# Sigmoid projections four ahead, a narrower wait for the last projection, and the last tile in halves

### What is the reference?

```python
h = rms_norm(x, g_norm[l])
proj = h @ w_in[l] + b_in[l]
gates = jax.nn.sigmoid(proj[..., o4:].reshape(B, L, N_BRANCHES, D))
...
y_h = v * x0 * jax.nn.silu(hy_z)            # v: after the long convolution
out_h = y_h @ w_hyena_out[l]
y_p = multiscale_pool_mixer(pl_in, pool_w[l], pool_b[l], pool_scale[l]) * jax.nn.silu(pl_z)
out_p = y_p @ w_pool_out[l]
merged = gates[..., 0, :] * out_h + gates[..., 1, :] * out_p
x = x + merged @ w_out[l]
return rms_norm(x, g_final)
```

### What does the change do?

The sigmoid projections run four ahead of the output projections in place of three. The last projection's wait for all 32 sums in `mg` becomes a wait for the sums of the 512 tokens that its next four tiles read. The last tile's residual, square and scaling are each done in two halves of 512 channels, and its result is stored in two DMAs; the mean square of the first half enters the square root as its bias.

```diff
+        st_half = sem("st_half")
...
@@ sync_program
                 e.wait_ge(o_sc, tc + 1)
-                e.dma_start(out=res_rows(out_d, tc), in_=ot(tc)).then_inc(st_out[tc % 4], 16)
+                if tc < 15:
+                    e.dma_start(out=res_rows(out_d, tc), in_=ot(tc)).then_inc(st_out[tc % 4], 16)
+                else:
+                    e.dma_start(out=res_rows(out_d, 15)[:, 0:512], in_=ot(15)[:, 0:512]).then_inc(st_out[3], 16)
+                    e.wait_ge(o_sc, 17)
+                    e.dma_start(out=res_rows(out_d, 15)[:, 512:1024], in_=ot(15)[:, 512:1024]).then_inc(st_half, 16)
             for k in range(4):
                 e.wait_ge(st_out[k], 64)
+            e.wait_ge(st_half, 16)
...
@@ pe_program
-            for n in range(3):
+            for n in range(4):
                 gate_p(n)
             for n in range(32):
-                if n + 3 < 32:
-                    gate_p(n + 3)
+                if n + 4 < 32:
+                    gate_p(n + 4)
                 out_p(n)
-            for n in range(3):
+            for n in range(4):
                 gate_h(n)
             for n in range(32):
-                if n + 3 < 32:
-                    gate_h(n + 3)
+                if n + 4 < 32:
+                    gate_h(n + 4)
                 out_h(n)
...
             for tc in range(16):
-                if tc == 0:
-                    e.wait_ge(h_mg, 32)
-                if tc >= 4:
+
+                if tc % 4 == 0:
+                    e.wait_ge(h_mg, 29 + tc // 4)
+                if tc < 4:
+                    e.wait_ge(h_tp, 29 + tc)
+                else:
                     e.wait_ge(o_add, tc - 3)
...
@@ act_program
-                e.activation(out=junk5, in_=ot(tc), func=AF.Square, accum_out=ss2_sb[:, tc:tc + 1]).then_inc(o_sq, 1)
-                e.wait_ge(o_sq, tc + 1)
-                e.activation(out=rs2_sb[:, tc:tc + 1], in_=ss2_sb[:, tc:tc + 1], func=AF.Sqrt, bias=epsc[:, 0:1],
-                             scale=1.0 / D).then_inc(o_std, 1)
+                if tc < 15:
...
+                else:
+
+                    e.activation(out=junk5[:, 0:512], in_=ot(15)[:, 0:512], func=AF.Square,
+                                 accum_out=ss_sb[:, 0:1]).then_inc(o_sq, 1)
+                    e.wait_ge(o_sq, 16)
+                    e.activation(out=rs_sb[:, 0:1], in_=ss_sb[:, 0:1], func=AF.Identity, bias=epsc[:, 0:1],
+                                 scale=1.0 / D).then_inc(o_sq, 1)
+                    e.wait_ge(o_add, 17)
+                    e.activation(out=junk5[:, 512:1024], in_=ot(15)[:, 512:1024], func=AF.Square,
+                                 accum_out=ss2_sb[:, 15:16]).then_inc(o_sq, 1)
+                    e.wait_ge(o_sq, 18)
+                    e.activation(out=rs2_sb[:, 15:16], in_=ss2_sb[:, 15:16], func=AF.Sqrt, bias=rs_sb[:, 0:1],
+                                 scale=1.0 / D).then_inc(o_std, 1)
...
@@ dve_program
             def residual(tc):
-                e.wait_ge(o_mm, 2 * tc + 2)
...
+                if tc < 15:
+                    e.wait_ge(o_mm, 2 * tc + 2)
+                    e.tensor_tensor(out=ot(tc), in0=ps[:, 1024 * p:1024 * (p + 1)], in1=xt(tc), op=ALU.add).then_inc(o_add, 1)
+                else:
+                    for half in range(2):
+                        cs = slice(512 * half, 512 * (half + 1))
+                        e.wait_ge(o_mm, 31 + half)
+                        e.tensor_tensor(out=ot(15)[:, cs], in0=bank(6 + half), in1=xt(15)[:, cs], op=ALU.add).then_inc(o_add, 1)
...
-                e.scalar_tensor_tensor(out=ot(tc), in0=ot(tc), scalar=rs2_sb[:, tc:tc + 1], in1=gfb, op0=ALU.mult,
-                                       op1=ALU.mult).then_inc(o_sc, 1)
+                for cs in (slice(0, 1024),) if tc < 15 else (slice(0, 512), slice(512, 1024)):
+                    e.scalar_tensor_tensor(out=ot(tc)[:, cs], in0=ot(tc)[:, cs], scalar=rs2_sb[:, tc:tc + 1], in1=gfb[:, cs],
+                                           op0=ALU.mult, op1=ALU.mult).then_inc(o_sc, 1)
```

More of the change, by code:

```diff
@@ L1140, in act_program @@
                     e.wait_ge(o_sq, tc)
-                e.activation(out=junk5, in_=ot(tc), func=AF.Square, accum_out=ss2_sb[:, tc:tc + 1]).then_inc(o_sq, 1)
-                e.wait_ge(o_sq, tc + 1)
-                e.activation(out=rs2_sb[:, tc:tc + 1], in_=ss2_sb[:, tc:tc + 1], func=AF.Sqrt, bias=epsc[:, 0:1],
-                             scale=1.0 / D).then_inc(o_std, 1)
+                if tc < 15:
+                    e.activation(out=junk5, in_=ot(tc), func=AF.Square, accum_out=ss2_sb[:, tc:tc + 1]).then_inc(o_sq, 1)
+                    e.wait_ge(o_sq, tc + 1)
+                    e.activation(out=rs2_sb[:, tc:tc + 1], in_=ss2_sb[:, tc:tc + 1], func=AF.Sqrt, bias=epsc[:, 0:1],
+                                 scale=1.0 / D).then_inc(o_std, 1)
[10 more added lines that the diff above has]
+                    e.activation(out=rs2_sb[:, 15:16], in_=ss2_sb[:, 15:16], func=AF.Sqrt, bias=rs_sb[:, 0:1],
+                                 scale=1.0 / D).then_inc(o_std, 1)
         def dve_program(e):
@@ L1448, in residual @@
                 p = tc % 4
-                e.tensor_tensor(out=ot(tc), in0=ps[:, 1024 * p:1024 * (p + 1)], in1=xt(tc), op=ALU.add).then_inc(o_add, 1)
+                if tc < 15:
[6 more added lines that the diff above has]
+                        e.tensor_tensor(out=ot(15)[:, cs], in0=bank(6 + half), in1=xt(15)[:, cs], op=ALU.add).then_inc(o_add, 1)
             residual(0)
```

### Where does the old version spend its time?

The page is one execution under the profiler, slowest core; times in us unless marked ns, Lnnn a source line. Parts: engine busy times, 40 slices in busy tenths (PEclk is TensorE's granted clock), DMA queues, the critical chain, the costliest instruction groups (busy, mean ns, idle before and its releaser), DMA issues.

```text
span 1045.9 us, 15742 instructions; the slowest of 8 cores (1039.3 to 1045.9 us)
## 1 busy us (share of the span) xinstructions
PE 961.1 (92%) x5600; PEld 543.8 (52%) x5600; DVE 681.2 (65%) x797; ACT 448.3 (43%) x666; POOL 74.2 (7%) x107
## 2 busy tenths in 40 slices
PE   2598899899999999989989998999999999999997
PEld 0443487644468644457764446865434444444343
DVE  2949779996849996876999684999611212122276
ACT  5856733446742444754244574244212121221243
POOL 3100000000000000000000000000000001343200
PEclk9998999999989999989999998999999999999999
DMA  8901311465211176111146621107692307031097
GB/s 270 228 14 21 60 42 41 127 154 138 41 41 45 38 202 152 59 26 61 41 104 172 143 40 40 43 22 200 156 254 67 68 1 161 1 57 25 23 296 245
DMA packets 34084, 102.50 MB, mean 98 GB/s; under 512 B 3731, under 2 KB 5589, under 8 KB 31960
## 3 DMA queue, kind: packets, MB, share of 16 engines
q1 hardware_dynamic: 20526, 77.40, 23.5%
q0 software_dynamic: 12896, 23.60, 14.3%
q10 hardware_dynamic: 586, 0.50, 0.2%
HBM read 109.35 MB, written 15.73 MB: 120 GB/s over the span
## 4 chain that ended last, share of the span: by engine, by line
PE 61%; DVE 21%; issue 9%; ACT 5%; DMA 3%; DVEq 0%; ACTq 0%; POOLq 0%; SPq 0%
PE ps L468 59%; DVE s_AR L1360 3%; DVE s_AR L1329 3%; DMA s_PW<-yps 2%; DVE s_AR L1352 1%; DVE s_AR L1342 1%; DVE s_AR L1340 1%; DVE s_AR L1321 1%; DVE s_AR L1322 1%; ACT s_AR L937 1%; DVE s_AR L1351 1%; DVE s_AR L1319 1%; DVE s_AR L1320 1%; DMA s_AR<-filt_w 1%; PE ps L479 1%
## 5 line engine op out<-in xcount | busy, mean ns | idle before, releaser
L468 PE MATMUL ps<-s_AR 128*128 128x256 bf16 (+1 forms) x2304 | 356.3, 313 | 14.5 <-ACT s_AR L937 7.0
L468 PEld LDWEIGHTS ps<-s_AR 128*128 128x128 bf16 x2304 | 227.3, 99 | 134.9 <-issue 24.0
L468 PE MATMUL ps<-s_HT,s_AR 128*128 128x512 bf16 x1024 | 234.4, 381 | 3.6 <-DVE s_HT L1213 2.6
L468 PE MATMUL ps<-s_HT,s_PW 128*128 128x512 bf16 x768 | 176.1, 382 | 6.8 <-ACT s_PW L1020 6.8
L468 PEld LDWEIGHTS ps<-s_HT,s_AR 128*128 128x128 bf16 x1024 | 100.6, 98 | 127.1 <-issue 8.5
L1254 DVE SCALAR_TENSOR_TENSOR s_AR<-s_AR,s_cw 128x1536 f32<-128x1536 f32 x96 | 118.9, 1280 | 17.6 <-ACT s_AR L931 10.3
L468 PEld LDWEIGHTS ps<-s_HT,s_PW 128*128 128x128 bf16 x768 | 75.3, 98 | 94.4 <-issue 9.4
L1434 DVE TENSOR_TENSOR s_AR<-ps,s_AR 128x512 bf16<-128x512 f32 x32 | 22.1, 692 | 93.7 <-PE ps L468 93.7
L1441 DVE TENSOR_TENSOR s_AR<-ps,s_AR 128x512 f32<-128x512 f32 x32 | 22.1, 692 | 88.4 <-PE ps L468 88.4
L468 PE MATMUL ps<-s_PW,s_AR 128*128 128x512 bf16 x256 | 61.5, 386 | 2.3 <-DMA s_PW<-yps 2.3
L1135 ACT ACTIVATE s_AR<-ps,s_bin 128x512 f32<-128x512 f32 x32 | 22.0, 687 | 88.5 <-PE ps L468 88.5
(11 more groups left out here) (118 smaller groups left out, 1022.5 us busy)
## 6 DMA issues: line engine op xcount, KB each, us to landing
s_AR<-ftab SPq DMA_DIRECT2D x32, 512.0 KB, 3.4
s_AR<-itab SPq DMA_DIRECT2D x16, 1024.0 KB, 11.7
s_AR<-x SPq DMA_DIRECT2D x16, 512.0 KB, 17.1
s_PW<-w_in POOLq DMA_DIRECT2D x16, 512.0 KB, 8.9
s_PW<-x SPq DMA_DIRECT2D x16, 512.0 KB, 7.4
out<-s_PW SPq DMA_DIRECT2D x16, 512.0 KB, 4.9
s_AR<-w_in POOLq DMA_DIRECT2D x8, 512.0 KB, 14.2
yhs<-s_AR SPq DMA_DIRECT2D x4, 1024.0 KB, 6.2
```

The costliest lines, as they stand in the source:

```text
L468: last = e.matmul(out, lhsT=l, rhs=r, start=(start and i == 0), stop=(stop and i == len(pairs) - 1))
```

### How long did it take before?

| | |
|---|---|
| time, median of 3 runs (lowest, highest) | 1050.9 us (1049.04, 1051.73) |
| time of the profiled execution | 1048.65 us |
| span of the profiled execution, slowest core (all cores) | 1045.9 us (1039.3 to 1045.9) |
| TensorE matmul busy | 961.1 us, 92% of the span |
| VectorE, ScalarE, GpSimd busy | 681.2, 448.3, 74.2 us |
| chain that ended last, by engine | PE 61%, DVE 21%, issue 9%, ACT 5%, DMA 3% |

### What did the forecast say?

TensorE was taken to set the pace; 1.7 + 1.7 + 4.0 + 1.0 = 8.4 us, cut to 7.9 for the uncertain clock term, off 1050.9 gave 1043.0 us, range 1040.0 to 1047.0.

### What happened to the run time?

Run time went down by 0.76%.

| | before | after |
|---|---|---|
| time, median of 6 runs (lowest, highest) | 1049.76 us (1048.68, 1051.73) | 1042.12 us (1041.21, 1042.54) |
| ratio, 95% interval | | 0.9924 [0.9912, 0.9937] |
| profiled execution: time | 1048.65 us | 1042.20 us |
| profiled execution: spans of the cores | 1039.3 to 1045.9 us | 1036.3 to 1040.3 us |

The kernel is faster by 0.76%, which is 8.0 us by the ratio (0.0076 x 1049.8) and 7.6 us by the medians. On the chip that ran the last two experiments most executions of every kernel had one or more dies at a lower clock; the times compared there are those of the others (2 of 6, 2 of 6, and 1 of 11 of the kernel before).

A forecast was written before the change was run, and what follows sets the result against it.

The forecast's parts named there:

- the first gap: TensorE's 2.32 us wait for spilled pool sums after the fourth sigmoid projection; a fifth leaves about 0.6, saving 1.7 us.
- the tail: From TensorE's end to the kernel's end: halved residual, square and last store save about 1 us in all.
- The second gap: Before the last projection: TensorE's 2.31 us wait for GpSimd's last addition and its slow matmuls vanish, saving 4.0 us.
- the fall: Lower TensorE clock after the wait before the last projection: some 1.7 us in slow matmuls, expected to vanish.
- The clock behind the first gap: Eight matmuls after the pool-sum wait return to full clock, saving another 1.7 us, less surely.
- the slow group: Eight matmuls after the pool-sum wait, taking 3.35 us instead of about 1.7 at the lower clock.
- The reading that the first half can't start early: Last tile: the residual's first half waits for tile 13's scaling until 1037.54, so residual ends near 1039.0, not 1039.54.
- The rival, loads and stores that pace the last stage once the gap is gone: Last stage, DMA 0.90 to 0.98 busy: with a later pool-sum load, only about 2 us remain; within 0.3% chance 0.07.

The follow-up runs named there:

- the last two experiments: The changed kernel unedited, 1039.91 and 1040.47 us; the changed kernel with the old wait for all 32 sums, 1043.11 and 1043.83 us.

### Why was the prediction right, and where its steps were off?

**The main cause.** The forecast was 7.9 us less, 1043.0 us; the kernel took 1042.12 us, 7.6 to 8.0 us less. Most of the gain is the gap before the last projection. TensorE had waited 2.31 us for GpSimd's last addition on every core, and on six of eight then ran its next matmuls at the lower clock. With the wait for only the sums of the first 512 tokens, the stretch from the last product to the first residual fell from 7.6 us (6.0 on the two cores that kept the clock) to 3.4 us on every core. With the old wait put back into the changed kernel it took 3.3 us more (two executions of each), and with the new wait as the only change the kernel took 1061.01 instead of 1063.87 us on another chip, ratio 0.9972 [0.9954, 0.9991]. In the mean over the cores of the two profiled executions this part is 3.8 of 5.5 us; the first gap gave 1.3, the tail 0.7, and the last stage gave 0.3 back (7.2 to 3.4; 113.2 to 111.9; 7.6 to 7.0; 51.9 to 52.1; rounded). The mean span fell by 3.3 us only (1042.1 to 1038.8), as everything ahead of the changed code came 2.2 us later in the second of these executions.

The weight loads behind that gap, on core 1 of the kernel before:

```profile
981.79 0.15 PEld L468 LDWEIGHTS ps<-s_AR 128*128 128x128 bf16 x1 [0.28 <-issue]
982.22 0.15 PEld L468 LDWEIGHTS ps<-s_AR 128*128 128x128 bf16 x1 [0.28 <-issue]
```

**The second gap, forecast at 4.0 us.** Right: 4.2 us with the clock's fall, 2.6 without. The forecast took the fall for granted. It came behind 23 of 32 such gaps of 2.31 us: on 6 of 8 cores of the kernel before, on 3 with four ahead as the only change, on 6 with the last tile in halves as the only change, and on 8 with the old wait put back into the changed kernel.

**The first gap, forecast at 1.7 us for the wait and 1.7 for the clock.** A fifth sigmoid projection was to fill most of TensorE's wait for the spilled pool sums. This step was mis-sized, as it took the profiled core for all cores. The wait for the pool sums had been 2.3 and 2.2 us on cores 1 and 2, 1.5 and 1.9 us on cores 4 and 6, and none on the other four. The stretch around it fell by 4.1 and 3.3 us, by 1.8 and 1.5 us, and by nothing (+0.3 at the most).

That the sum came out near the measured 7.6 to 8.0 us is in part luck. The metric is the slowest core, and in the profiled execution cores 1 and 2 had ended last (1045.9 and 1045.3 us against 1042.6 for the next); their four stretches fell by 8.8 and 8.6 us together. But after the change core 5 ended last, which had no such wait. Its stretches fell by 3.3 us, it reached them 3.4 us later, and its span was 1040.3 us both times. Which cores ended last in the other executions of the kernel before is not known.

The price holds for the cores that wait. With four ahead as the only change the time fell by 1.9 us on another chip, with an interval that reaches zero, and there the load came so late that up to 3.0 us of waiting stayed. What remained of the gap, forecast as 0.6 us, was 0.8 us on one core, 0.3 on another and nothing that the waits list on six.

**The clock behind the first gap, expected to be kept.** Right on all eight cores, where at most 0.8 us of waiting was left. On the other chip, with four ahead as the only change, two cores still waited 2.8 and 3.0 us and then ran slow matmuls, so four ahead does not keep it by itself. The low clock shows as weight loads 0.43 us apart, twice the 0.21 of full clock. The forecast set the 3.35 us of the slow group against 1.72 us; that is the step from one group to the next, and the like figure at full clock is 1.89 us. The 1.7 us came out even so: the slow group and the one behind it took 3.15 and 1.99 us from start to start, 1.7 us more than two steps of 1.73:

```profile
762.71 3.35 PE L468 MATMUL ps<-s_PW,s_AR 128*128 128x512 bf16 x8 [2.32 <-DMA s_PW<-yps]
765.86 2.15 PE L468 MATMUL ps<-s_HT,s_AR 128*128 128x512 bf16 x8
767.85 1.89 PE L468 MATMUL ps<-s_PW,s_AR 128*128 128x512 bf16 x8
```

The Trainium skill, TensorE: Matmul & The Clock Gate, section "What's actually happening", says that the throttled state is the default and that activity releases it; the traces agree in so far as the matmuls at half pace at both gaps come right behind an idle time, and after one or two groups the pace is back. Its section "Wait — 56ns, not 53.3ns?" gives 426.7 and 215.7 ns from one matmul of 512 columns to the next at the two clocks; the weight loads 0.43 us apart, and 1.72 us for eight at full clock (0.215 each), agree with it.

**The tail, forecast at 1 us.** Nearly right: from the last residual instruction to the end 7.6 to 7.7 us became 6.6 to 7.5 us, 0.7 less in the mean, and it was 6.5 to 6.9 us with the last tile in halves as the only change. The reading that the first half can't start early, since VectorE still scales tile 13, held: on the six cores where no store held it up the second half starts 51.8 us after the first residual, where the whole one had started, so of the residual only its own length is saved (0.69 instead of 1.23 us). The time with that change alone, ratio 0.9997 [0.9975, 1.0019], is too blunt to show it.

**The rival, loads and stores that pace the last stage once the gap is gone.** As forecast it would have left only about 2 us of the gain; in the mean the last stage gave back 0.3 us. It acted on two of eight cores. Waits of VectorE on core 5 after the change (us in total, times, longest):

```profile
DVE s_PW L1475 <- PE ps L476: 9.5, 8, 2.7
DVE s_PW L1475 <- DMA out<-s_PW: 6.2, 7, 1.7
```

It waited seven times for a store to free its buffer, 6.2 us in all, and the stage took 52.9 us (core 4: 53.4) instead of 51.8. Those two cores were among the last to end, at 1040.3 and 1039.9 us (core 6 with the latter). With the old wait put back, four cores also took 52.4 to 53.6 us, and with the new wait as the only change the four cores at full clock took 51.9, so it is not the new wait that made it so. The rest of the change is not cleared. At full clock no core took more than 51.9 us in the three kernels that leave the last tile whole (16 cores), while every trace with the tile in halves has one to four cores with 52.3 us or more (13 of 32 cores at full clock). Each is one execution, and nothing was run to tell a cause from chance. That the stage was 1.1 to 1.6 us longer on these two cores of the profiled execution is shown; what decides which cores it meets stays open.

### What carries over to other kernels?

Where one engine waits for all of a producer's results but reads them block by block, waiting for the block it reads first takes the producer's last latency off the path, and with it the slow matmuls that an idle TensorE may show behind a gap. On eight cores, read a gap on every core before pricing it: only a gap of the cores that end last is worth its length in the time. A gain below the spread of the runs is read from the stretch between two instructions in the trace, and work put into a wait for a load is worth as much as that load is late, and its own length at most; the lateness varied here by core, execution and chip.

### What did the runs show of the hardware?

After gaps of 2.31 us with TensorE busy before them, the granted clock fell in 23 of 32 cases; when it did, the stretch to the first residual grew by 1.5 to 1.8 us. The two gaps of 2.16 and 2.32 us ahead of the output projections in the kernel before were followed by the low clock too. Gaps of 1.05, 1.55 and 1.94 us in the kernel before left the clock at full speed. But their length alone did not decide. Of all waits for the pool sums in the traces of this case, none up to 1.94 us was followed by slow matmuls, 14 between 2.00 and 5.56 us were, and five, of 2.34, 2.71, 2.73, 2.88 and 3.44 us, were not. Core 2 of the kernel before and core 1 with the new wait as the only change:

```profile
762.10 3.25 PE L468 MATMUL ps<-s_PW,s_AR 128*128 128x512 bf16 x8 [2.16 <-DMA s_PW<-yps]
```

```profile
771.86 1.89 PE L468 MATMUL ps<-s_PW,s_AR 128*128 128x512 bf16 x8 [3.44 <-DMA s_PW<-yps]
```

On one chip a die ran the last stage at a granted clock of 0.95 in the mean while TensorE was busy without a gap (0.88 in one stretch of 10 us), 177 matmuls in 40 us instead of 187. Full use alone did not keep full clock there, which lengthened the stage from 51.9 to 54 us in kernels with the old and the new wait alike.

The same 3 MB of pool sums were waited for by anything between 0 and 5.6 us with three sigmoid projections ahead, depending on core and chip.
